# Expert weights loaded two slabs at a time in a mixture-of-experts block

## The edit

A transfer now carries two neighbouring slabs (2 MB) into two neighbouring places of the ring, so that a block has six transfers and the ring holds three of them. SyncE waits until the second of the two places is free before it issues the transfer, and only the first slab's semaphore is raised; ScalarE waits on that semaphore for either slab. The first six slabs, the last four slabs and the loop are all changed alike.

```diff
--- before.py
+++ after.py
@@ -377,8 +377,8 @@
         sp.wait_ge(sem("y_gated"), NT)
         sp.dma_start(x_t[:, 1, :], x_rows[1]).then_inc(sem("x_in1"), 16)
         sp.wait_ge(sem("y_out"), NT)
-        for k in range(RING):
-            sp.dma_start(ring[:, k, :], w1_rows[0, 0, k]).then_inc(sem(f"w_in{k}"), 16)
+        for k in range(0, RING, 2):
+            sp.dma_start(ring[:, k:k + 2, :], w1_rows[0, 0, k:k + 2].rearrange("c p f -> p c f")).then_inc(sem(f"w_in{k}"), 16)
         for j in range(2, NT):
             sp.wait_ge(sem("h_done"), j - 1)
             sp.dma_start(x_t[:, j % 2, :], x_rows[j]).then_inc(sem(f"x_in{j % 2}"), 16)
@@ -1304,17 +1304,20 @@
             sp.wait_ge(sem("split"), i * CH + c - RING + 1)
 
         def load_w1(i, e, chunks=range(KD)):
-            for c in chunks:
-                free(i, c)
-                src = w1_rows[0, e, c] if isinstance(e, int) else w1_rows[0, one(e), c].rearrange("o p f -> (o p) f")
-                sp.dma_start(ring[:, c % RING, :], src).then_inc(sem(f"w_in{c}"), 16)
+            for c in chunks[::2]:
+                free(i, c + 1)
+                if isinstance(e, int):
+                    src = w1_rows[0, e, c:c + 2].rearrange("c p f -> p c f")
+                else:
+                    src = w1_rows[0, one(e), c:c + 2].rearrange("o c p f -> (o p) c f")
+                sp.dma_start(ring[:, c % RING:c % RING + 2, :], src).then_inc(sem(f"w_in{c}"), 16)
 
         def load_w2(i, e):
-            for c in range(KD, CH):
-                free(i, c)
+            for c in range(KD, CH, 2):
+                free(i, c + 1)
                 k = 2 * (c - KD)
-                sp.dma_start(ring[:, c % RING, :].rearrange("p (k f) -> p k f", k=2),
-                             w2_rows[0, one(e), :, k:k + 2, :].rearrange("o p k f -> (o p) k f")).then_inc(sem(f"w_in{c}"), 16)
+                sp.dma_start(ring[:, c % RING:c % RING + 2, :].rearrange("p c (k f) -> p (c k) f", k=2),
+                             w2_rows[0, one(e), :, k:k + 4, :].rearrange("o p k f -> (o p) k f")).then_inc(sem(f"w_in{c}"), 16)
 
         load_w1(0, 0, range(RING, KD))
         with sp.Fori(0, n1) as i0:
@@ -1322,10 +1325,10 @@
             load_w2(i0 + 1, expert(i0))
 
         e = expert(n1)
-        for p in range(CH - KD):
-            free(n1 + 1, p)
-            sp.dma_start(ring[:, p, :].rearrange("p (k f) -> p k f", k=2),
-                         w2_rows[0, one(e), :, 2 * p:2 * p + 2, :].rearrange("o p k f -> (o p) k f")).then_inc(sem(f"w_in{p}"), 16)
+        for p in range(0, CH - KD, 2):
+            free(n1 + 1, p + 1)
+            sp.dma_start(ring[:, p:p + 2, :].rearrange("p c (k f) -> p (c k) f", k=2),
+                         w2_rows[0, one(e), :, 2 * p:2 * p + 4, :].rearrange("o p k f -> (o p) k f")).then_inc(sem(f"w_in{p}"), 16)
         sp.wait_ge(sem("split"), n1 * CH + CH)
         for j in range(NT):
             sp.dma_start(h_rows[j], h_dram[j * P:(j + 1) * P, :]).then_inc(sem("h_in"), 16)
@@ -1477,7 +1480,7 @@
 
             if not (first(i) and c < RING):
                 act.wait_ge(sem("used"), i * CH + c - RING + 1)
-            act.wait_ge(sem(f"w_in{c}"), (i + 1) * 16 if c < KD else i * 16)
+            act.wait_ge(sem(f"w_in{c - c % 2}"), (i + 1) * 16 if c < KD else i * 16)
             end = first(i) and c == KD - 1
             nc.scalar.activation(w_hi[:, c % RING, :], ring[:, c % RING, :], ACT.Copy).then_inc(sem("high"), 5 if end else 1)
 
```

## The program it belongs to

```python
hid = xb @ w1[e] + b1[e]                       # xb: 128 tokens x 1024, w1[e]: 1024 x 2048
return clamped_swiglu(hid) @ w2[e] + b2[e]     # w2[e]: 1024 x 1024
# ... for each block of 128 rows, sorted by expert; then y[row_tok] += yout * row_gate
# h = h + y; out = rms_norm(h); all in float32
```

## Where the time went without the edit

| | before |
|---|---|
| median of 3 runs | 1819.65 us (1811.8 to 1834.38) |
| profiled execution: own time, span | 1818.73 us, 1817.0 us |
| TensorE busy (matmul) | 1695.8 us (93%) |
| VectorE busy | 1231.4 us (68%) |
| ScalarE busy | 966.3 us (53%) |
| queue of SyncE and all other hardware transfers | 443.60 MB, 63.1% of 16 engines' span |
| expert loop, from one block's `w1` bias matmuls to the next's (1137.65 to 1173.54 us) | 35.9 us |

### Profiler output for the unedited kernel

How to read it: one execution, slowest core, us unless ns; L and a number is a source line. 1 busy time by engine, 2 the same in 40 slices (tenths; PEclk the granted TensorE clock), 3 DMA queues, 4 the chain that set the end, 5 groups by cost and what they waited for, 6 DMA issues and landing times.

```text
span 1817.0 us, 23118 instructions
## 1 busy us (share of the span) xinstructions
PE 1695.8 (93%) x8006; PEld 1333.5 (73%) x8006; DVE 1231.4 (68%) x920; ACT 966.3 (53%) x826; POOL 136.2 (7%) x175
## 2 busy tenths in 40 slices
PE   6999999999995799999999999999999999999970
PEld 3445488888754588888888888888888888888860
DVE  2034433433135598899889888988898899889845
ACT  2200131231110577776777667766777676777641
POOL 1000101101010000000000000000000000000004
PEclk9999996896996799999999999999999999999995
DMA  8002700000070599999999999999999999999956
GB/s 336 0 29 90 200 1 0 0 0 0 1 275 24 222 372 388 390 367 375 391 385 371 374 390 383 364 386 391 367 374 389 392 367 372 392 389 366 375 204 231
DMA packets 110473, 487.12 MB, mean 268 GB/s; under 512 B 9965, under 2 KB 26989, under 8 KB 77614
## 3 DMA queue, kind: packets, MB, share of 16 engines
q1 hardware_dynamic: 97454, 443.60, 63.1%
q0 software_dynamic: 11664, 42.47, 6.0%
q10 hardware_dynamic: 1328, 0.67, 0.1%
HBM read 455.78 MB, written 30.93 MB: 268 GB/s over the span
## 4 chain that ended last, share of the span: by engine, by line
PE 63%; DVE 2%; issue 1%; POOL 1%; ACT 0%; DMA 0%; POOLq 0%; ACTq 0%; DVEq 0%
PE PS L1421 57%; PE PS L1395 3%; PE PS L1414 3%; DVE ring L1623 1%; POOL ring L1383 1%; DVE w_lo L1558 1%; DMA x_rows<-xn_rows,index 0%; ACT w_hi L1482 0%; DMA y_rows<-y_out 0%; POOL stat L1372 0%; POOL x_rows L1383 0%; POOL glu L1383 0%; POOLq L1294 0%; DVE hid L1571 0%; DVE ring L1614 0%
## 5 line engine op out<-in xcount | busy, mean ns | idle before, releaser
L1558 DVE TENSOR_TENSOR w_lo<-ring,w_hi 128x2048 fp32r<-128x2048 f32 x384 | 853.9, 2285 | 89.2 <-ACT w_hi L1482 89.2
L1482 ACT ACTIVATE w_hi<-ring 128x2048 fp32r<-128x2048 f32 x384 | 709.8, 1908 | 51.6 <-issue 26.2
L1421 PE MATMUL PS<-w_hi,x_hi 128*128 128x512 f32 x1024 | 279.2, 395 | 0.6 <-DVE w_lo L1558 0.6
L1421 PE MATMUL PS<-w_hi,x_lo 128*128 128x512 f32 x1024 | 275.8, 391 | 0.0
L1421 PE MATMUL PS<-w_lo,x_hi 128*128 128x512 f32 x1024 | 274.6, 390 | 0.0
L1421 PEld LDWEIGHTS PS<-w_hi,x_lo 128*128 128x128 f32 x1024 | 193.3, 189 | 41.1
L1421 PEld LDWEIGHTS PS<-w_lo,x_hi 128*128 128x128 f32 x1024 | 192.5, 188 | 40.4
L1421 PEld LDWEIGHTS PS<-w_hi,x_hi 128*128 128x128 f32 x1024 | 190.9, 189 | 40.2 <-DVE w_lo L1558 1.3
L1421 PE MATMUL PS<-w_hi,a_hi 128*128 128x512 f32 x512 | 159.0, 392 | 0.0
L1421 PE MATMUL PS<-w_hi,a_lo 128*128 128x512 f32 x512 | 158.6, 391 | 0.0
L1421 PE MATMUL PS<-w_lo,a_hi 128*128 128x512 f32 x512 | 158.1, 390 | 0.0
(11 more groups left out here) (282 smaller groups left out, 1710.7 us busy)
## 6 DMA issues: line engine op xcount, KB each, us to landing
ring<-in_moe_w SPq DMA_DIRECT2D x384, 1024.0 KB, 7.9
y_rows<-y_out POOLq DMA_DIRECT2D x32, 512.0 KB, 8.1
y_rows<-blank SPq DMA_DIRECT2D x15, 512.0 KB, 6.6
ring<-in_w_in SPq DMA_DIRECT2D x8, 768.0 KB, 18.4
arena<-in_w_in SPq DMA_DIRECT2D x8, 512.0 KB, 11.5
arena<-in_w_out SPq DMA_DIRECT2D x1, 4096.0 KB, 13.9
x_t<-in_x SPq DMA_DIRECT2D x6, 512.0 KB, 6.2
ring<-h_rows SPq DMA_DIRECT2D x4, 512.0 KB, 5.2
```

Source lines behind the costliest of these rows:

```text
L1421: m = pe.matmul(out[:, q * 512:(q + 1) * 512], x, w[:, q * 512:(q + 1) * 512], start=False, stop=stop and w is wl, skip_group_check=True)
L1482: nc.scalar.activation(w_hi[:, c % RING, :], ring[:, c % RING, :], ACT.Copy).then_inc(sem("high"), 5 if end else 1)
L1558: nc.vector.tensor_tensor(w_lo[:, s, :], ring[:, s, :], w_hi[:, s, :].bitcast(F32), ALU.subtract) \
```

## Forecast, written ahead of the run

The prediction took TensorE, busy throughout at 35.9 us a block, to bound the expert loop. It added 0 us per block and 1 to 2 us at the loop's ends, forecasting 1821 us, range 1812 to 1850.

## On the chip

New time over old: 1.0197, so slower.

The changed kernel took 1869.64 us (median of 4 runs, 1852.64 to 1889.76) against 1826.56 us of the kernel before beside it (4 runs, 1811.8 to 1834.38). The ratio is 1.0197, with a 95% interval of 1.0141 to 1.0252: slower by about 2%, clear of noise. The runs of both scatter by about 1% to either side.

What follows compares the result with a forecast made beforehand.

Steps and rivals of the forecast that it cites:

- TensorE bounded the loop: In the expert loop TensorE was taken as busy all the time, at 35.9 us a block, so the change could only hold or lose.
- a pair lands 7.5 us after its issue: Ring loads: a pair takes at least 7.5 us to land, from the shortest 1 MB landing of 4.8 us.
- the delays of 1 to 2 us: At VectorE in the expert loop: slab 6 was to arrive 1 to 2 us late, where the margin is wide.
- the sum is 0 us per block: Expert loop: later issues were to add 0 us per block, and 1 to 2 us at the loop's ends.
- The margin at slab 0: Between VectorE finishing the low half of slab 0 and TensorE taking it: 3 us, called the narrowest point.
- 1.1 us of slack per block: Transfers in the expert loop: at full share (392 GB/s) a block's loads need 34.8 us, leaving 1.1 us of slack.
- the strongest way to slower: Expert loop: transfers idle after each late issue, making it load-bound at 37.1 us a block, near 1857 us; slower by over 2%: 0.15.
- 1.2 us a block: Added time in the load-bound expert loop, counted 31 times to reach near 1857 us.

## Afterwards

### Why the prediction was wrong

The main cause: the weights come in slabs of 1 MB into a ring of six places, and each place of the ring now comes round through a loop without TensorE (issue, landing, ScalarE, VectorE, issue), and pairing lengthens it twice, by the wait for the second place before the issue and by the wait for the second slab's bytes before the work. One turn takes 36.2 to 38.3 us, 37.3 on average, against TensorE's 35.9 us per block. What shows it: with the late issue alone the kernel took 1.0017 of the time before, with the late landing alone 1.0003, and with both, still in transfers of 1 MB, 1.0186; the change itself took 1.0197.

- That TensorE bounded the loop and nothing that the change removes lay on its path: right. TensorE was busy for 1000 of 1000 us before, and no kernel here was clearly faster.
- That a pair lands 7.5 us after its issue: this is the step that was mis-sized. 7.5 us is the landing in an empty queue. The shortest measured was 7.2 us, the median 10.1, and the last pair of a block took 10.9 to 13.0 us: VectorE frees a pair of places every 4.4 us there, faster than 5.0 us per pair at 420 GB/s, and GpSimd's store comes in between. The prediction followed two pairs only, slabs 4 to 7, and neither of the `w2` pairs (slabs 8 to 11), through which the loop closes.
- That the delays of 1 to 2 us fall where the margin is wide, and so the sum is 0 us per block: this is the step that failed. A margin between VectorE and TensorE takes up a delay once. Here the late slab makes VectorE late, VectorE's lateness issues the next load late, and the delay comes back each block until TensorE waits. The margin at slab 0 was read too small even so: it was put at 3 us, with TensorE taking the low half at 1174.3 us, but TensorE loaded it at 1175.9 us, 4.7 us after VectorE had it ready, and the loss came all the same. The margin to hold against the delay was that of the ring's loop. By the growth of a block (37.4 - 35.9 = 1.5 us) and the added 2.2 and 2.5 us, that margin was about 3.2 us, an estimate; 4.7 us go beyond it, 2.2 or 2.5 alone don't, and the two runs with one delay each, at 1.0017 and 1.0003, bear it out.
- That transfers had 1.1 us of slack per block, from 380/0.97: too small, since the share counts slow packets as busy too (0.96 at 295 GB/s in one stretch of 2 us, with the store under way). Stretches of 2 us moved up to 453 GB/s before and 444 after.
- That the strongest way to slower was a loop bound by loads, at 37.1 us a block and 1857 us, with a chance of 0.15: the figures are near the 37.4 us and 1869.64 us measured, and the transfers are idle more after late issues, as it said. The nearness is in part luck, since its 1.2 us a block was worked out from no row and the bound is another. What binds is the time round the loop: the order of work on ScalarE and VectorE alone took the ratio from 1.0197 to 1.0058, and the share of the transfers is lower after (0.95) than before (0.97).
- Where the loss sits: in the loads of slabs 8 to 11. With only slabs 10 and 11 loaded singly the ratio was 1.014 (1.005 to 1.023), as the chain then turned through slabs 8 and 9, in 36.7 us in the turn shown; with all four loaded singly the ratio was 0.9975, though four 2 MB transfers per block were left. Behind these slabs come VectorE's clamps, ScalarE's rounding of slab 11 and the end of a block, all in order, before the next block's slabs can free places.

The Trainium skill, in "DMA: Bandwidth & Descriptors" (section Bandwidth), has the rule "Batch DMAs to ≥1 MiB for ≥75% of peak", which the slabs met before the change. The trace agrees with it: 1 MB slabs ran at 399 to 453 GB/s while a backlog stood, 2 MB pairs at 406 to 444, so there was no rate to win with the larger transfer.

### What to carry to other kernels

Larger transfers in a ring of fixed size are fewer places: a pair is issued when its last place is free and used when its last byte is there. Before such a change, add up the loop through one place (issue, landing behind its neighbours in the queue, each consumer in its program order, back to the issue) and compare it with the bound engine's period; a delay that goes round this loop is paid each time, and a consumer's margin hides it only once. Look for the place where the consumers have other work in order between two slabs, and keep the loads small there: here singles for `w2` and pairs for `w1` cost nothing, and gained nothing either (0.9975, 0.9932 to 1.0018).

### What the runs showed of the hardware that was not expected

GpSimd's gather of the next tokens, the same instruction in all kernels, took 979 ns before and in the kernel with only `w1` pairs, and 2725 ns in the changed one. Groups of GpSimd from 700 to 1700 us, before, then after:

```profile
L1350 POOL DMA_INDIRECT x_rows<-xn_rows,index x27 | 26.4, 979 | 21.5 <-POOL index L1347 21.5
```

```profile
L1353 POOL DMA_INDIRECT x_rows<-xn_rows,index x27 | 73.6, 2725 | 21.5 <-POOL index L1350 21.5
```

Its length goes with where it falls beside VectorE's subtraction of the low half. One gather before, then VectorE's subtraction and the gather beside it in the changed kernel (start, us, engine, line):

```profile
1163.40 0.98 POOL L1350 DMA_INDIRECT x_rows<-xn_rows,index  x1 [0.80 <-POOL index L1347]
```

```profile
1150.87 2.29 DVE L1561 TENSOR_TENSOR w_lo<-ring,w_hi 128x2048 fp32r<-128x2048 f32 x1 [0.67 <-ACT w_hi L1485]
...
1151.35 2.66 POOL L1353 DMA_INDIRECT x_rows<-xn_rows,index  x1 [0.79 <-POOL index L1350]
```

Before, VectorE is idle from 1162.7 to 1164.5 us; after, the gather starts inside a subtraction that ends at 1153.16, and ends 0.85 us behind it. The kernel with only slabs 10 and 11 loaded singly has both kinds (700 to 1700 us): 19 gathers began while a subtraction of the low half ran and took 2.20 to 2.23 us, the other 8 took 0.98 or 0.99 us. With both delays and 1 MB transfers, 24 of 27 began inside a subtraction and took 2.19 to 2.96 us, so the size of the transfers is not what lengthens them. In these kernels the long gathers ended 0.8 to 0.9 us after the subtraction that was running when they began. That is what a gather held until the subtraction ends would show; no run changes its place alone. The subtraction itself took 2285 ns in the mean before and 2287 ns after, and the gather is on neither chain shown here.
